# Four words of space behind each of the four tiles of weight parts

### Which function is being tuned?

```python
proj = jnp.einsum('btd,dc->btc', x, w_in)                       # first layer
p = jnp.einsum('bsd,dn->bsn', xn, w_in.astype(jnp.float32))     # second layer
h = h + jnp.einsum('bsm,md->bsd', mix, w_out.astype(jnp.float32))
p = jnp.einsum('bsd,de->bse', h, w_in[l])                       # third layer
y = jnp.einsum('bse,ed->bsd', jnp.concatenate([a, b], axis=-1), w_out[l])
```

### What was edited?

`wparts` becomes four tiles of 1,028 words each, of which the first 1,024 are used. Tile 2 * (i % 2) + x holds part x (0 high, 1 low) of unit i. From the start of `wparts` the tiles lie at 0, 16, 32 and 48 bytes modulo 64; before, all were at 0. What is allocated behind `wparts` moves by 64 bytes. Both pools change.

```diff
     def __init__(self, K, stack, units, first, depth=2, width=1024):
         self.units, self.first, self.start, self.depth, self.width = units, first, first, depth, width
         self.buf = K.sb(stack, "wring", [128, depth, width])
-        self.parts = K.sb(stack, "wparts", [128, 2, 2, width], F32R)
+        self.parts = K.sb(stack, "wparts", [128, 4, width + 4], F32R)
+        self.columns = width
 
     def raw(self, i):
         return self.buf[:, i % self.depth, :]
 
     def part(self, i, x):
-        return self.parts[:, i % 2, x, :]
+        return self.parts[:, 2 * (i % 2) + x, 0:self.columns]
```

### What did one profiled run look like?

The page is one execution under the profiler, slowest core; times in us unless marked ns, Lnnn a source line. Parts: engine busy times, 40 slices in busy tenths (PEclk is TensorE's granted clock), DMA queues, the critical chain, the costliest instruction groups (busy, mean ns, idle before and its releaser), DMA issues.

```text
span 2958.5 us, 52464 instructions
## 1 busy us (share of the span) xinstructions
PE 2801.7 (95%) x21272; PEld 2184.0 (74%) x21272; DVE 1667.3 (56%) x3149; ACT 1271.6 (43%) x2321; POOL 224.9 (8%) x281
## 2 busy tenths in 40 slices
PE   8999999999998999999999999998889899989998
PEld 6766777776666777777777777776788777768776
DVE  3555755653447534665555466674566754552656
ACT  4343534323124445555557344434444344542134
POOL 0000000000000011111110004345400000000000
PEclk9999999999999999999999999998999999999999
DMA  3010111124323552323333325547644363421024
GB/s 120 29 43 22 51 50 36 58 72 160 102 80 120 165 165 60 94 73 87 87 87 85 96 101 165 165 131 263 203 139 146 141 237 118 149 77 49 30 71 150
DMA packets 188368, 316.58 MB, mean 107 GB/s; under 512 B 78288, under 2 KB 119520, under 8 KB 186464
## 3 DMA queue, kind: packets, MB, share of 16 engines
q1 hardware_dynamic: 188128, 313.23, 33.2%
HBM read 239.19 MB, written 73.99 MB: 106 GB/s over the span
## 4 chain that ended last, share of the span: by engine, by line
PE 73%; DVE 15%; ACT 5%; DMA 3%; issue 2%; SPq 2%; DVEq 0%; ACTq 0%
PE ps L263 18%; PE ps L265 17%; PE ps L264 17%; PE ps L2682 3%; PE ps L913 3%; PE ps L2388 3%; PE ps L2414 2%; DVE wparts L331 2%; PE ps L2401 2%; PE ps L838 1%; ACT wparts L323 1%; PE ps L812 1%; PE ps L786 1%; DVE ST L3076 1%; DVE h L1427 1%
## 5 line engine op out<-in xcount | busy, mean ns | idle before, releaser
L263 PE MATMUL ps<-xs,wparts 128*128 128x512 f32 (+1 forms) x1664 | 703.5, 423 | 15.8 <-DVE xs L1532 9.2
L265 PE MATMUL ps<-xs,wparts 128*128 128x512 f32 (+1 forms) x1664 | 655.1, 394 | 0.0
L264 PE MATMUL ps<-xs,wparts 128*128 128x512 f32 (+1 forms) x1664 | 654.9, 394 | 0.0
L331 DVE TENSOR_TENSOR wparts<-wring,wparts 128x1024 fp32r<-128x1024 f32 x248 | 306.8, 1237 | 325.8 <-ACT wparts L323 301.8
L263 PEld LDWEIGHTS ps<-xs,wparts 128*128 128x128 f32 (+1 forms) x1664 | 313.3, 188 | 139.3 <-issue 71.6
L323 ACT ACTIVATE wparts<-wring 128x1024 fp32r<-128x1024 f32 x248 | 263.3, 1062 | 286.9 <-PE ps L265 224.5
L265 PEld LDWEIGHTS ps<-xs,wparts 128*128 128x128 f32 (+1 forms) x1664 | 313.3, 188 | 72.6
L264 PEld LDWEIGHTS ps<-xs,wparts 128*128 128x128 f32 (+1 forms) x1664 | 314.4, 189 | 57.2 <-issue 3.6
L2492 ACT ACTIVATE Pm<-Pm,ml 128x128 f32<-128x128 f32 (+1 forms) x384 | 169.0, 442 | 112.0 <-DVE ml L2563 111.8
L2563 DVE CUSTOM_DVE_ANT_0 Pm<-ps,mask 128x128 f32<-128x128 f32 (+1 forms) x384 | 110.9, 349 | 177.9 <-PE ps L2388 177.9
L2336 POOL COPY perm<-qkg 128x1024 f32<-128x1024 f32 x32 | 63.4, 2016 | 1498.7 <-ACT qkg L367 1228.3
(11 more groups left out here) (412 smaller groups left out, 4858.8 us busy)
## 6 DMA issues: line engine op xcount, KB each, us to landing
wring<-in_wo SPq DMA_DIRECT2D x96, 512.0 KB, 3.5
ops<-rw SPq DMA_DIRECT2D x32, 640.0 KB, 6.2
wring<-in_w SPq DMA_DIRECT2D x39, 512.0 KB, 3.5
wring<-in_w2a SPq DMA_DIRECT2D x29, 512.0 KB, 6.0
wring<-in_w2u SPq DMA_DIRECT2D x28, 512.0 KB, 4.0
wring<-in_wg SPq DMA_DIRECT2D x24, 512.0 KB, 3.5
wring<-in_w2v SPq DMA_DIRECT2D x24, 512.0 KB, 4.2
MB<-wst SPq DMA_DIRECT2D x48, 256.0 KB, 4.9
```

The source lines that it names most:

```text
L263: nc.tensor.matmul(out, a, c, start=start, stop=False)
L264: nc.tensor.matmul(out, b, c, start=False, stop=False)
L265: return nc.tensor.matmul(out, a, d, start=False, stop=stop)
L331: K.nc.vector.tensor_tensor(W.part(i, 1), W.raw(i), W.part(i, 0).bitcast(F32), ALU.subtract).then_inc(*K.dve.done("w_lo", W.first + i))
```

### How fast was the old version?

| What | Value |
|---|---|
| three timed runs, median (lowest to highest) | 2959.48 us (2955.87 to 2963.27) |
| span of the profiled execution | 2958.5 us |
| TensorE matmul (PE) busy | 2801.7 us, 95% of the span |
| TensorE weight load (PEld) busy, beside the matmuls | 2184.0 us, 74% |
| VectorE (DVE) busy | 1667.3 us, 56% |
| ScalarE (ACT) busy | 1271.6 us, 43% |
| GpSimd (POOL) busy | 224.9 us, 8% |
| DMA, over the span | mean 107 GB/s |

### Did it help?

The kernel needs nearly the same time, 0.25% more.

The kernel after took 2968.31 us (median of 7 runs, 2965.51 to 2970.98), beside 2960.10 us for the kernel before (7 runs, 2955.87 to 2963.36). The ratio is 1.0025, with a 95% interval of 1.0014 to 1.0036: slower by 4 to 11 us.

A forecast was written before the change was run, and what follows sets the result against it. The projections were taken to bound the kernel (`mm3`: 52% of the chain that ended last). First pool 20 us more, `mixA` 6 less, `mixB` 1.3 more: 15 us, nearly all reaching the end, about 2972 us, range 2944 to 2990.

The forecast's parts named there:

- That a matmul's time depends on where its operands lie: Projection matmuls: median 389 ns where both operands lie at 0 modulo 64, 395 or 396 where they differ by 32.
- 7 ns for 32 bytes: Projection matmuls: operands 32 bytes apart cost about 7 ns each, against equal offsets.
- The strongest way to a faster kernel: Projections: equal offsets make streams meet, mixA's layout explains 396; 18 us less, 2941 us; faster by over 0.3%: chance 0.20.
- That equal bytes modulo 64 decide: Projection matmuls: operands both at 0, or both at 32, modulo 64 are the good case, at 389 ns.
- the change's cost with `mixB`: Late stage: 384 matmuls with mixB rise by 3.5 ns each, 1.3 us more.
- The price per tile, added up over the tiles: Against operands at 0: even units add 1.2 ns a matmul, odd units 5.8, 3.5 on average.
- half of the price of 32: Tiles 16 or 48 bytes off: no row gives a price, so 3.5 ns a matmul was taken as an estimate.
- 20 us in the first pool: First pool: 5,760 matmuls against operands at 0, 3.5 ns more on average, 20 us more.
- 6 us back in the late stage: Late stage: 1,728 matmuls with mixA fall from 7 to 3.5 ns of extra cost, 6 us less.
- That nearly all of it reaches the end: Whole kernel: TensorE is busy 95% of the span, so nearly all of the 15 us reaches the end.
- the middle one of the three outcomes: Whole kernel's time: within 0.3% of the kernel before, chance 0.32; slower by over 0.3% had 0.48.

### Why was the prediction right in direction and near in size, and where it was wrong?

**The main cause.** The change takes away equal addresses. In the kernel before, all four weight tiles of the first pool lie at the same bytes modulo 256 as the activations `xs` with which they are multiplied. The three matmuls of one product, timed from the start of the first to the start of the next product, then settle at 680 ns (from the sixth product on of a stretch without a wait). After the change each unit has at least one tile 16, 32 or 48 bytes off, and a product takes 693 ns (odd units) or 696 (even units). Over the 4,756 matmuls of the first pool that follow one another closely, this is 10.9 us, more than the whole difference of 9.5 us between the two profiled spans. Two runs isolate it. With the buffers behind the tiles shifted by the same 64 bytes but the tiles left equal, the ratio to the kernel before was 1.0002 (0.9994 to 1.0011). With the first pool's tiles left equal among themselves but put 128 bytes further from `xs`, the kernel took 2977.75 us in its one run, 17.8 more than before; 15.1 of them lie in the closely following matmuls of the first pool.

**That a matmul's time depends on where its operands lie: right.** The prediction read it from median durations before, 389 ns with `xs` and `mixB`, 395 and 396 with `mixA`, and put it down to address: 7 ns for 32 bytes. The test in the other direction bears it out: moving the late weight parts by 32 bytes, so that they lie as `mixA` does, brought those medians to 389 and the time to 2948.89 us, a ratio of 0.9966 (0.9952 to 0.9979) to the kernel before. The price was right too: in spacing, 32 bytes cost (700.1 - 680.1) / 3 = 6.7 ns a matmul. The strongest way to a faster kernel had two parts, that equal offsets are what makes two streams meet and that `mixA` is slow by its layout; both are refuted by the same run. (Its 18 us also took 4 ns for every row with `mixA`; the row 388/395 with `mixA` loaded would have allowed 7.)

**That equal bytes modulo 64 decide: wrong, it is modulo 256.** The rows before could not tell the two apart: the good pairs were equal by either count and the bad pair differed by 32. With 64 unused bytes behind the tiles and nothing else changed, `mixB` moves by 64 bytes against the weight parts, and a product with it went from 680.8 to 699.7 ns. So the change's cost with `mixB`, forecast as 1.3 us from the tile offsets and measured as 1.6 us, comes as well from the mere shift, which by itself cost 1.8 us there; that this term came out close is luck.

**The price per tile, added up over the tiles: wrong.** Even units (tiles at 0 and 16 bytes) were to lose 1.2 ns a matmul and odd units (32 and 48) 5.8, because high tiles serve two matmuls of three and 16 bytes were given half of the price of 32. Settled, the even units lose (696.0 - 680.1) / 3 = 5.3 ns and the odd ones (693.3 - 680.1) / 3 = 4.4. There is no half price: with both high tiles equal to `xs` and only the low ones 16 bytes off, the kernel took 2967.47 us, a ratio of 1.0032 (1.0022 to 1.0043).

**20 us in the first pool: mis-sized, 10.9 us.** The settled loss is larger than the 3.5 ns assumed on average, but fewer matmuls pay it. Of 5,760, 1,004 wait, make way for other work or ran at a granted clock of 0.5, and their spacing moved by less than a microsecond in sum. And the kernel before has the close spacing only after a start: the first product of an uninterrupted stretch takes 692 ns, the next 688, then 683, then 680. After the change the first two products in even units take 691. Stretches are short, so much of what equal addresses could give was not there to lose: 10.9 us over 4,756 matmuls is 2.3 ns each.

**6 us back in the late stage: wrong, 1.5 us.** By the same prices per tile, it was above all the odd units that were to gain, because their high tile comes to lie as `mixA` does. It does, but the low tile beside it lies 16 bytes off, and a product settles at 695 ns with `mixA` moving, from 700, not near 680. Both tiles have to match: where both tiles of the late odd units were made to lie as `mixA` does, a product settled at 680.3 ns.

**That nearly all of it reaches the end: right.** The matmuls that follow one another closely account for 11.0 us (10.9 with `xs`, 1.6 with `mixB`, less 1.5 with `mixA`), the rest of TensorE's time gave back 1.55, and the span grew by 9.5. The forecast itself counted less than its words say: even 95% of 15 us, on top of 2959.5, would make about 2974, and 2972 is 12.5 on top. The errors of size went against each other in part, first pool less and late stage less, so the time came out 8 us longer where 12 were forecast; that closeness is in part luck. And a rise of 0.25% lies in the middle one of the three outcomes, within 0.3%, which was held less likely (0.32) than a rise above it (0.48).

### What carries over to other kernels?

When float32r matmuls of 512 columns follow one another, each with its own weight load as here, let both parts of the stationary operand and the moving operand begin at the same byte modulo 256 in each partition, and look again whenever anything is allocated ahead of them: 32 bytes of unused space in the right place gave 0.34% here, the change's four words behind each tile took 0.25%. Spreading the tiles over different offsets was no help here. Measure the spacing of starts in the timeline: median durations point the right way, but unevenly, and with `xs` moving those of the three lines of `mm3` rose by 0, 3 and 8 ns where the settled spacing rose by 4.4 to 5.3. Price an effect on the part of the matmuls that run uninterrupted and long enough to settle, not on all of them.

### What did the hardware show that was not expected?

The settled time of a product (three matmuls, from start to start) by distance, moving operand less stationary operand, modulo 256; both tiles of a unit are alike unless two distances are given, high and low. Each figure is worked out from starts in the trace of the kernel named.

| Distance, bytes | Operands | product, ns | Kernel |
|---|---|---|---|
| 0 | xs moving; mixB loaded | 680.1; 680.8 | before |
| 0 | mixA moving; mixA loaded | 680.0; 681.5 | second pool 32 bytes later |
| 32; 224 | mixA moving; mixA loaded | 700.1; 699.9 | before |
| 64; 192 | mixA moving; mixA loaded | 686.7; 700.0 | second pool 32 bytes earlier |
| 192 | mixB loaded | 699.7 | 64 unused bytes behind the tiles |
| 128 | xs moving; xs loaded | 697.9; 697.1 | first pool's tiles 128 bytes further from xs |
| 224 | xs moving | 699.8 | both tiles of odd units 32 bytes off, odd units |
| 0 and 240 | xs moving | 696.0 | after, even units |
| 0 and 240 | xs moving | 692.3 | high tiles at 0, low tiles at 16, all units |
| 224 and 208 | xs moving | 693.3 | after, odd units |

At distance 0 with `xs` moving, a product falls from 692 ns to 680 over the first three of a stretch and then stays there, its matmuls 226 or 227 ns apart; after the change the spacing goes on alternating (between 228 and 236 ns in a late even unit). One distance, 64 with mixA moving, is nearly as good as 0. The distance is not the whole of it: in the two rows at 0 and 240 the tiles lie alike, and the means differ because in the second 85 of 335 products ran at 680 ns and the others at 693 to 699. What in the chip brings this about, no run here shows. The Trainium skill ("TensorE: Matmul & The Clock Gate", "Step-by-step: what each phase is for") says that TensorE reads the moving operand and the weights through two independent ports; by that alone the distance between them would not matter. Here it does, by up to 20 ns in 680, and the measurement decides.
